# The second block's feed-forward input by seven half-size products a unit (Strassen's scheme)

**Profile.** The page is one execution under the profiler, slowest core; times in us unless marked ns, Lnnn a source line. Parts: engine busy times, 40 slices in busy tenths (PEclk is TensorE's granted clock), DMA queues, the critical chain, the costliest instruction groups (busy, mean ns, idle before and its releaser), DMA issues.

```text
span 3091.8 us, 36379 instructions
## 1 busy us (share of the span) xinstructions
PE 3075.3 (99%) x15162; PEld 2554.5 (83%) x15162; DVE 1574.5 (51%) x1899; ACT 1076.7 (35%) x1181; POOL 238.8 (8%) x138
## 2 busy tenths in 40 slices
PE   9999999999999999999999999999999999999999
PEld 7798978888888797888888788888888778888887
DVE  7565555553336655555335754544434766443432
ACT  3324344443233434444323332333322342333321
POOL 0002100100000010011001000110100000100100
PEclk9999999999999999999999999999999999999999
DMA  4412312222321131222233122222222322222222
GB/s 172 116 55 82 137 55 97 93 105 99 127 92 69 68 137 55 95 95 98 106 103 97 68 97 97 93 95 97 94 108 93 105 70 107 86 94 108 90 101 96
DMA packets 47564, 297.67 MB, mean 96 GB/s; under 512 B 7075, under 2 KB 7331, under 8 KB 13396
## 3 DMA queue, kind: packets, MB, share of 16 engines
q1 hardware_dynamic: 42336, 285.91, 26.0%
q10 hardware_dynamic: 5108, 10.02, 1.4%
HBM read 291.16 MB, written 4.75 MB: 96 GB/s over the span
## 4 chain that ended last, share of the span: by engine, by line
PE 93%; DVE 4%; ACT 2%; issue 1%; DMA 0%; ACTq 0%; SPq 0%; POOL 0%; DVEq 0%
PE G L462 85%; DVE wL L1739 1%; PE psS L832 1%; ACT wH L1294 1%; PE psS L1059 1%; PE G L1064 1%; DVE mxt L1991 1%; PE psS L1173 0%; PE G L1182 0%; PE psT L559 0%; DVE ws L2556 0%; PE psT L1209 0%; PE G L1097 0%; PE psS L976 0%; ACT ws L1394 0%
## 5 line engine op out<-in xcount | busy, mean ns | idle before, releaser
L462 PE MATMUL G<-hH,wH 128*128 128x512 f32 x2560 | 1013.6, 396 | 4.5 <-DVE ws L2593 1.9
L462 PE MATMUL G<-hH,wL 128*128 128x512 f32 x2560 | 997.7, 390 | 0.0
L462 PE MATMUL G<-hL,wH 128*128 128x512 f32 x2560 | 996.7, 389 | 0.0
L1739 DVE TENSOR_TENSOR wL<-raw,wH 128x2048 fp32r<-128x2048 f32 x260 | 626.5, 2410 | 541.8 <-ACT wH L1294 541.6
L462 PE MATMUL G<-wsr,wH 128*128 128x512 f32 (+1 forms) x2512 | 744.1, 379 | 1.4 <-DVE wsr L2383 0.7
L1294 ACT ACTIVATE wH<-raw 128x2048 fp32r<-128x2048 f32 x263 | 502.2, 1910 | 678.6 <-PE G L462 659.9
L462 PEld LDWEIGHTS G<-hH,wH 128*128 128x128 f32 x2560 | 480.7, 188 | 116.6 <-issue 15.8
L462 PEld LDWEIGHTS G<-hH,wL 128*128 128x128 f32 x2560 | 480.4, 188 | 102.3
L462 PEld LDWEIGHTS G<-hL,wH 128*128 128x128 f32 x2560 | 481.0, 188 | 98.1 <-issue 1.2
L462 PEld LDWEIGHTS G<-wsr,wH 128*128 128x128 f32 x2512 | 462.5, 188 | 92.3 <-DVE wsr L2383 2.2
L462 PE MATMUL G<-wsr,wL 128*128 128x512 f32 (+1 forms) x1256 | 475.1, 378 | 0.0
(11 more groups left out here) (298 smaller groups left out, 2478.0 us busy)
## 6 DMA issues: line engine op xcount, KB each, us to landing
raw<-in_units SPq DMA_DIRECT2D x263, 1024.0 KB, 4.8
ws<-bias_rows SPq DMA_DIRECT2D x2, 1536.0 KB, 15.0
bias_rows<-ws ACTq DMA_DIRECT2D x1, 2560.0 KB
x<-in_x SPq DMA_DIRECT2D x4, 512.0 KB, 7.8
ws<-in_mem ACTq DMA_DIRECT2D x2, 1024.0 KB, 4.8
ws<-bias_rows ACTq DMA_DIRECT2D x1, 2048.0 KB, 9.2
out_x<-x SPq DMA_DIRECT2D x3, 512.0 KB, 7.2
ws<-in_decay ACTq DMA_DIRECT2D x1, 1280.0 KB, 8.4
```

Source lines behind the costliest of these rows:

```text
L462: mm = pe.matmul(o, mv if swap else wt, wt if swap else mv, start=first and n == 0, stop=last and n == 2)
L1739: V.tensor_tensor(wL[:, g.p, :], raw[:, g.p, :], wH[:, g.p, :].bitcast(F32), ALU.subtract)\
```

**Timings so far.**

- median of 3 runs: 3094.48 us (3094.21 to 3094.58)
- profiled execution, span: 3094.23 us, 3091.8 us
- PE, PEld busy: 3075.3 us (99%), 2554.5 us (83%)
- DVE, ACT, POOL busy: 1574.5 (51%), 1076.7 (35%), 238.8 (8%)
- the chain that ended last: PE 93%, DVE 4%, ACT 2%
- DMA engines' share of queue 1: 26.0%
- mean granted clock (PEclk): 1.0

**Task.**

```python
D_FF_2 = -(-8 * D_MODEL // (3 * 256)) * 256      # 2816
...
        h = rmsnorm(x, norm_ffn_g[l])
        gt, up = jnp.split(h @ w_ffn_in[l], 2, axis=-1)
        x = x + (jax.nn.silu(gt) * up) @ w_ffn_out[l]
```

**Modification.** In 9 of the 11 pairs of each layer of the second block, a unit's product is cut into halves in three directions: width (the contraction), outputs, and tokens. Instead of eight products of the halves there are seven, on sums and differences of weight parts (made by POOL, in place in `raw` and `wL`) and of token parts (made once a layer), and the results are joined: some by going on adding into the same PSUM region, some by a copy (ACT) and an addition (DVE). A product is 4 slices x 3 passes of 128x128 weights with 256 columns. Each of the 14 weight operands of a pair is rounded by ACT and subtracted by DVE by itself, in pieces of 128x512. The normed tokens are now scaled before the product instead of after it. The low part of the hidden result moves from POOL to DVE, after the last product for most. The first two pairs stay as they were, while the token parts are prepared. The weight data and its order are unchanged.

The diff, its core:

```diff
-JOBS_2 = 72
+JOBS_2 = 54
...
+PAIRS = FT // 2
+FIRST_7 = 2
+MID_7 = PAIRS - FIRST_7 - 2
+PRODUCTS = (("g", 1), ("g", 2), ("u", 1), ("g", 5), ("g", 6), ("u", 2), ("u", 5), ("g", 7), ("u", 6), ("g", 4), ("u", 7),
+            ("g", 3), ("u", 3), ("u", 4))
+SLOTS = (0, 1, 2, 3, 4, 5, 6, 0, 1, 2, 3, 7, 4, 5)
+MADE = (0, 1, 2, 3, 4, 5, 7, 11, 6, 9, 8, 10, 12, 13)
+NP = len(PRODUCTS)
+def behind(idx):
+    return MADE.index(idx) + 1
+def freed(idx):
+    held = [n for n in range(idx) if SLOTS[n] == SLOTS[idx]]
+    return held[-1] + 1 if held else max(n for n in range(NP) if SLOTS[n] == SLOTS[idx]) + 1 - NP
...
+        xn = ws[:, 28:36, :]
+        xb = {(i, s): xn[:, 4 * i:4 * i + 4, 256 * s:256 * s + 256] for i in range(2) for s in range(2)}
+        sums_t = {n: tiles4(ws, 36 + 2 * (n - 1)) for n in (1, 2, 3, 4)}
+        X_SRC = {"11": xb[0, 0], "21": xb[1, 0], "22": xb[1, 1], "t1": sums_t[1], "t2": sums_t[2], "t3": sums_t[3],
+                 "t4": sums_t[4]}
+        X_OF = {1: "11", 2: "21", 3: "22", 4: "t4", 5: "t1", 6: "t2", 7: "t3"}
+        XH, XL = {}, {}
+        for n, name in enumerate(("11", "21", "t1")):
+            XH[name], XL[name] = tiles4(wsr, 10 + 4 * n), tiles4(wsr, 12 + 4 * n)
+        for n, name in enumerate(("t2", "t3", "t4", "22")):
+            XH[name], XL[name] = tiles4(hH, 2 * n), tiles4(hL, 2 * n)
+        def piece(w, idx):
+            s_ = SLOTS[idx]
+            return w[:, s_ // 4, s_ % 4 * 512:s_ % 4 * 512 + 512].rearrange("p (k c) -> p k c", c=P)
+        def part(p, t, i):
+            return raw[:, p, :].rearrange("p (k t c) -> p k t c", t=2, c=P)[:, 4 * i:4 * i + 4, t, :]
+        def operand7(idx):
+            p = "gu".index(PRODUCTS[idx][0])
+            n = PRODUCTS[idx][1]
+            if n == 5:
+                return piece(wl_raw, idx)
+            return part(p, *{1: (0, 0), 2: (0, 1), 3: (0, 1), 4: (1, 1), 6: (0, 0), 7: (1, 0)}[n])
...
+        REGION = {("g", 1): G[:, 0, 0:256], ("g", 5): G[:, 1, 0:256], ("g", 2): psS[:, 1, 0:256],
+                  ("u", 1): G[:, 2, 0:256], ("u", 5): G[:, 3, 0:256], ("u", 2): psT[:, 1, 0:256]}
+        INTO = {1: 1, 6: 1, 7: 1, 4: 1, 2: 2, 5: 5, 3: 5}
...
+            def seven(first=False):
+                needs = {2: 0, 4: 1, 8: 2, 9: 3, 12: 4}
+                for idx, (of, n) in enumerate(PRODUCTS):
+                    if first and idx in (0, 2):
+                        pe.wait_ge(job_free, c.job.v + (1 if idx == 0 else 2))
+                    if first and idx in (0, 1, 3, 4, 7, 9, 11):
+                        pe.wait_ge(xl_ready, c.xt.v * 7 + {0: 1, 1: 2, 3: 3, 4: 4, 7: 5, 9: 6, 11: 7}[idx])
+                    if idx == 0:
+                        pe.wait_ge(save7, c.k7.v)
+                    elif idx == 2:
+                        pe.wait_ge(add7, c.e7.v)
+                    elif idx == 7:
+                        pe.wait_ge(save7, c.k7.v + 3)
+                    elif idx == 10:
+                        pe.wait_ge(save7, c.k7.v + 6)
+                    elif idx in (4, 8, 9, 12):
+                        pe.wait_ge(add7, c.e7.v + needs[idx])
+                    pe.wait_ge(low7, c.p7.v - NP + behind(idx))
+                    o = REGION[of, INTO[n]]
+                    high, low = XH[X_OF[n]], XL[X_OF[n]]
+                    for k in range(4):
+                        for m, (w, h) in enumerate(((wH, high), (wH, low), (wL, high))):
+                            mm = pe.matmul(o, piece(w, idx)[:, k, :], h[:, k, :],
+                                           start=(n in (1, 2, 5) and k == 0 and m == 0), stop=(k == 3 and m == 2),
+                                           skip_group_check=True)
+                    mm.then_inc(prod7, 1)
+                c.p7.off += NP
...
+            def ffn7(final=False):
+                first_jobs()
+                for n in range(2 * FIRST_7 - 2):
+                    plain(h_op)
+                seven(first=True)
+                with c.repeat(MID_7, p7=NP, e7=7, k7=7, unit=2):
+                    seven()
+                seven()
+                c.xt.off += 1
+                def hidden(k):
+                    if k == 0:
+                        pe.wait_ge(save7, c.k7.v)
+                        pe.wait_ge(add7, c.e7.v)
+                    if k % 2 == 0:
+                        pe.wait_ge(ffn_ready, c.hd.v + (k // 2 + 2))
+                residual(a_op, operand=hidden, pieces=(range(0, 8), range(8, 16), range(16, 22)), final=final)
...
-                ffn(l == 1)
+                ffn7(l == 1)
...
+                sums_of = {3: 1, 4: 3, 7: 2, 11: 4, 6: 5, 8: 7, 10: 6, 12: 8}
+                def round_(idx, ahead=0):
+                    at = ahead
+                    if idx in (0, 2):
+                        p = idx // 2
+                        act.wait_ge(raw_in[p], (c.unit.base + (c.unit.off + 2 * at)) * 8 + 16)
+                    if idx in sums_of:
+                        act.wait_ge(sum7, c.s7.v + (8 * at + sums_of[idx]))
+                    act.wait_ge(prod7, c.p7.v + (NP * at + freed(idx)))
+                    ins = activation(piece(wH, idx), operand7(idx), ACT.Copy)
+                    ins.then_inc(round7, 1)
+                    if idx in (9, 13):
+                        act.wait_ge(round7, c.p7.v + (NP * at - NP + behind(idx)))
+                        activation(tick[:, 1:2], neghalf[:], ACT.Copy).then_inc(wh_ready, 1)
+                def save(m):
+                    of, n = PRODUCTS[m]
+                    act.wait_ge(prod7, c.p7.v + (m + 1))
+                    if m == 1:
+                        act.wait_ge(add7, c.e7.v)
+                    elif m == 5:
+                        act.wait_ge(add7, c.e7.v + 1)
+                    to = tn if of == "g" else sq[:, 1]
+                    t, at = {2: (0, left), 5: (1, right), 6: (0, right)}[n]
+                    activation(to[:, t, at], REGION[of, INTO[n]], ACT.Copy).then_inc(save7, 1)
...
+                def seven(i, last=False):
+                    for m in range(NP):
+                        if m in (1, 3, 4, 5, 6, 8):
+                            save(m)
+                        for idx in {0: (5, 7), 1: (11,), 2: (6, 9), 3: (8,), 4: (10,), 5: (12, 13)}.get(m, ()):
+                            round_(idx)
+                        if not last:
+                            for idx in {9: (0, 1), 12: (2, 3), 13: (4,)}.get(m, ()):
+                                round_(idx, 1)
+                        elif m in (6, 7, 9):
+                            hidden_high({6: 0, 7: 1, 9: 2}[m])
+                        elif m == 10:
+                            c.unit.off += 2
+                            split(prod7, c.p7.v + 11)
+                            hidden_high(3)
+                        elif m == 13:
+                            split(prod7, c.p7.v + NP)
+                            c.unit.off -= 4
+                        if m == 9:
+                            act.wait_ge(add7, c.e7.v + 3)
+                            act.wait_ge(prod7, c.p7.v + 10)
+                            activation(sq[:, 0, 1, right], tn[:, 1, right], ACT.Silu)
+                            activation(sq[:, 0, 1, left], REGION["g", 1], ACT.Silu).then_inc(save7, 1)
+                        elif m == 12:
+                            act.wait_ge(add7, c.e7.v + 5)
+                            activation(sq[:, 0, 0, :], tn[:, 0, :], ACT.Silu).then_inc(act_g, 1)
...
+                for i in range(FIRST_7):
+                    if i == FIRST_7 - 1:
+                        act.wait_ge(xn_ready, c.xt.v + 1)
+                        x_high(("11", "21"))
...
+                act.wait_ge(job_done, c.job.v - 1)
+                for idx in (0, 1, 2):
+                    round_(idx)
+                x_high(("t1",))
+                round_(3)
+                act.wait_ge(job_done, c.job.v)
+                x_high(("t2",))
+                round_(4)
+                x_high(("t3", "t4", "22"))
+                seven(FIRST_7)
+                with c.repeat(MID_7, p7=NP, e7=7, k7=7, s7=8, unit=2):
+                    seven(FIRST_7)
+                seven(FIRST_7, last=True)
...
+                def low(idx, ahead=0):
+                    dve.wait_ge(round7, c.p7.v + (NP * ahead - NP + behind(idx)))
+                    if idx in (3, 6):
+                        dve.wait_ge(sum7, c.s7.v + (8 * ahead + (3 if idx == 3 else 7)))
+                    V.tensor_tensor(piece(wL, idx), operand7(idx), piece(wH, idx).bitcast(F32), ALU.subtract)\
+                        .then_inc(low7, 1)
+                    if idx in (9, 13):
+                        dve.wait_ge(low7, c.p7.v + (NP * ahead - NP + behind(idx)))
+                        V.memset(tick[:, 0:1], 0.0).then_inc(wl_ready, 1)
...
+                def add(m):
+                    of = "u" if m in (5, 10, 12) else "g"
+                    to = sq[:, 1] if of == "u" else tn
+                    n, r, t, at, saved = {1: (1, 1, 0, left, 1), 5: (5, 1, 0, left, 4), 7: (7, 1, 1, right, 2),
```

(251 more changed lines are left out.)

1 line of the change is left out of this document (added).

**Forecast.** TensorE was taken to bound the kernel, 99% busy. 3094.5 us, less 32 for cheaper matmuls, plus 12 for entry and exit and 4 for waits in the pairs, gave 3078 us, range 3062 to 3096.

**After the run.** Run time went up by 2.1%.

The changed kernel takes 3157.62 us (median of 4 runs, 3156.51 to 3161.78) against 3094.35 us before: the ratio is 1.0207, with a 95% interval of 1.0195 to 1.022. It is 63 us slower; 3078 us was forecast, 16 us faster. Its profiled span is 3155.7 us against 3091.8 us.

A forecast was written before the change was run, and what follows sets the result against it.

The forecast's parts named there:

- its work in a pair: DVE in a pair of units: 14 low parts, 6 adds and the product, about 13.5 us, fitting PE's 20 us.
- the critical add: DVE's add after the second product, needed before the fifth starts, 5.7 us into a pair; expected at 4.5 to 5.5 us.
- the allowance of 0 to 0.5 us a pair: Time allowed in each pair for the add after the second product and the added waits, about 4 us in all.
- only one tight place: Little slack at the add after the second product, while DVE still ends the last pair's product and low parts.
- the price of the matmuls: PE in a pair: 168 matmuls of 256 columns at 0.119 us, 20.0 us instead of 21.8; 32 us less in all.
- Entry and exit: Idle PE at the stage's ends: 3 to 4 us entry, about 2.5 us exit a layer; some 12 us for two.
- The strongest way to the other side: DVE's add and low parts, slowed by POOL, over 1.5 us late every pair: 3102 us; slower had 0.12.

**Why the prediction was wrong.**

**The main cause.** The eight sums of weight parts that POOL (GpSimd) makes for every pair of weight units stop DVE (VectorE), and PE (TensorE) waits for DVE. With these sums cut to 8 of their 512 columns, and all else kept but the place of one operand, the kernel takes 3082.8 us instead of 3157.6 us: 75 us, more than the 63 us by which the change lost. Beside POOL, the first low parts of a pair (DVE's subtractions that give the low half of a weight operand, 512 elements each) take 1.62 us instead of 0.66 us, and the two steps of the hidden product that read only SBUF 1.78 and 1.48 us instead of 0.69 and 0.42 us. In a pair DVE is busy for 19.2 us instead of 12.7 us. The product then frees its PSUM region late, and the add after the second product comes late behind it. PE waits 1.8 us for the one in each of 16 pairs, and 1.5 us for the other in nine of them; in the other seven its granted clock fell to the lower level (a mean of 0.92 over that stretch against 1.00 in the second layer) and its slower matmuls filled that time. The pair takes 23.9 us either way, where it took 21.8 us before the change and 20.2 us with the small sums.

**It is the slowing, not the lateness of the sums.** With the small sums held back by memsets on POOL, so that they ended about as late as the real ones, the kernel took 3084.5 us. With the small sums early and a POOL sum of two unrelated SBUF tensors beside each, it took 3136.0 us: 3.3 of the 3.75 us a pair came back. They came back as waits for adds and low parts; the wait of 1.8 us for the hidden product did not, since the product's first step there started ahead of POOL and was not stopped. That this one wait comes from the sums is shown by taking them out, not by putting other work in. A filler that read one constant tile twice brought back 23 us of the 75. The 0.48 us a pair that no filler brought back stay unassigned; over 16 steps from pair to pair they are 8 us. The longer waits at the entries of the two layers, where there was no filler, are 12 us more, which makes 20 of the 22 us that stayed away.

**Why DVE was mis-sized.** The prediction said that 512 elements cost DVE 0.6 to 0.75 us, that its work in a pair was 13.5 us, and that the critical add would end at 4.5 to 5.5 us of a pair, ahead of its limit of 5.7 us. This is the step that failed, and with it the allowance of 0 to 0.5 us a pair, 4 us in all, for waits in the pairs: 3.75 us a pair came, 60 us. Alone, DVE's part was right: with the small sums its pair took 12.7 us and the critical add ended 4.2 us into it. Beside the real sums it took 19.2 us and the add ended at 9.3 us. The forecast's 0.6 to 0.75 us is a quarter of what 2048 elements cost in the kernel before (2.29 us alone, 2.99 us beside POOL). What POOL costs DVE doesn't scale with DVE's size: 0.7 us was lost once, to the 0.84 us that one POOL operation had left. After the change a pair has eight POOL sums, and each can stop a DVE operation for up to 1.1 us, be it of 512 or of 256 elements. The forecast also named only one tight place. The larger wait, 1.8 us, was at another: the third product needs the PSUM region that the last pair's hidden product frees, and began 4.8 us into a pair instead of 2.9 us.

**What the stop is.** The one that starts first goes through and the other waits; where POOL is first, DVE loses nearly all the time that POOL's operation had left. DVE's product step that started 0.1 us ahead of a POOL sum took 0.68 us, and the step behind it took 1.51 us. The longer POOL's operation, the longer the stop: a DVE split of 1024 elements took 3.41 us instead of 1.22 us beside a POOL sum of 1024 elements that had 2.3 us left. POOL waits as well: its sum of 8 elements takes 0.20 us alone and 0.65 us beside DVE's low parts, as long as one of them. A DVE add or product with one input in PSUM took 0.41 us with POOL or without, and low parts beside a POOL memset stayed at 687 ns. The Trainium skill, "SBUF — State Buffer", section "Who interferes with whom", says this: DVE with two inputs from SBUF contends with a GpSimd instruction that reads SBUF and not with one that only writes it, DVE with at most one SBUF input does not contend outside its two-port modes, and "Issue order, not op shape, decides who blocks." This case's traces agree with these sentences, with the numbers above. The same section calls it an exclusive lock, and for DVE's two-port modes one that lasts for the whole instruction. Here a low part and a sum together took 1.63 us in lockstep and not 0.66 + 1.29 = 1.95 us, so neither holds it for its whole duration.

**Right: the price of the matmuls.** The forecast had 0.119 us for a matmul of 256 columns and 20.0 us for a pair. With small sums the pair took 20.16 us, so 9 pairs in 2 layers save 18 x (21.76 - 20.16) = 29 us where 32 us were foretold.

**Entry and exit.** The forecast had 3 to 4 us of idle PE at the entry of a layer's stage and 2.5 us at its exit. The exit took 2.1 us. The entry took 9.7 us of waits (0.5, 3.3 and 5.9 us) in each layer, and between and behind them PE ran for a while at the lower of its two clock levels, 1.2 GHz: the mean granted clock is 0.90 over the 50 us around each entry, and 0.97 with the weight sums small. With the weight sums small the waits were 3.9 us, so the rest is again POOL beside DVE, here with DVE splits of 1024 elements at 2.3 us instead of 1.2 us. With the token sums out as well it was 2.1 us and the kernel took 3076.9 us.

**The sum.** With its weight sums nearly free the scheme gains 3094 - 3083 = 11 us: 29 us of matmuls less about 12 us of waits at entry and exit, and some 6 us that no wait names; the lower clock around the two entries (0.97) can be about 3 us of them. The forecast of 16 us would have been nearly right for a POOL that doesn't touch DVE (17 us with the token sums left out as well). In the real kernel the 8 steps from pair to pair in each layer lose 3.75 us each, 60 us in both layers, and the entries 5.8 us a layer (9.7 - 3.9), 12 us: 72 of the 75 us. The lower clock at the entries fits the rest in size, but no run separates it.

The strongest way to the other side was named rightly (adds and low parts slowed while POOL works), but it was priced at 1.5 us of wait a pair, 3102 us in all, where two waits of 3.3 us came (3.6 us from start to start).

**What to carry to other kernels.**

Moving work to an idle POOL is not free when its inputs and DVE's both lie in SBUF. Price a POOL operation by what is left of it when DVE's starts (here up to 1.1 us for 512 elements, 2.2 us for 1024), whatever the size of DVE's operation, and look whether one on PE's path is hit. When DVE's work is cut into many short operations, more of them can meet such a stop. A saving of 7% of PE's time in a stage (1.6 of 21.8 us a pair) is gone with one or two such stops, so look at the order of starts on all the engines that release PE, and at their busy shares in the stage and not over the whole span: here DVE was 58% busy over the span and 80% in the pairs.

**What the runs showed of the hardware.**

- A POOL tensor_tensor with SBUF inputs and a DVE tensor_tensor with two SBUF inputs exclude each other for most of their time. At 512 float32 elements: DVE 0.66 to 1.62 us, POOL 1.29 to 1.63 us; POOL with 8 elements 0.20 to 0.65 us.
- Where POOL starts first, DVE loses nearly what POOL's operation has left to run: 0.7 of 0.84 us, and 2.2 of 2.3 us, beside POOL operations of 1024 elements.
- One input in PSUM frees DVE of it (0.41 us in both cases); a POOL memset (1024 elements, 0.95 us) left DVE's low parts at 0.687 us.
- Behind waits of 1.8 us in a stretch of pairs, PE's granted clock fell to 1.2 GHz in seven pairs of the first layer (mean 0.92) and in none of the second (1.00). The pairs took 23.9 us in both.
- Matmuls of 256 columns with full weights run at 0.12 us from start to start, so that half the columns cost 53% of 0.227 us.
